# S5 outputs between the products of a light tile, another order of weight loads, the first band bias on ScalarE's queue

**Trace summary.** How to read it: one execution, slowest core, us unless ns; L and a number is a source line. 1 busy time by engine, 2 the same in 40 slices (tenths; PEclk the granted TensorE clock), 3 DMA queues, 4 the chain that set the end, 5 groups by cost and what they waited for, 6 DMA issues and landing times.

```text
span 761.8 us, 12437 instructions; the slowest of 8 cores (745.5 to 761.8 us)
## 1 busy us (share of the span) xinstructions
PE 731.5 (96%) x5302; PEld 706.4 (93%) x5302; DVE 275.0 (36%) x641; ACT 203.2 (27%) x362; POOL 169.8 (22%) x154
## 2 busy tenths in 40 slices
PE   8999989999899999999999999999999999799895
PEld 7888889999899999999999899999989999698795
DVE  4730582006280997830022107006034051333302
ACT  5785623122111112110102311211212202523222
POOL 1001372131213313312100323332522503000011
PEclk9999999999999999999999999999999999999998
DMA  8999432432405347352199554795595649998451
GB/s 230 308 302 272 137 112 71 152 115 80 153 29 177 87 149 215 109 192 83 22 302 297 177 166 108 215 208 195 127 249 165 151 145 257 315 321 270 137 171 63
DMA packets 54666, 133.97 MB, mean 176 GB/s; under 512 B 13844, under 2 KB 23188, under 8 KB 54068
## 3 DMA queue, kind: packets, MB, share of 16 engines
q1 hardware_dynamic: 37908, 113.58, 50.0%
q10 hardware_dynamic: 16704, 19.61, 8.7%
HBM read 119.24 MB, written 15.95 MB: 177 GB/s over the span
## 4 chain that ended last, share of the span: by engine, by line
PE 75%; DMA 9%; issue 3%; ACT 3%; SPq 3%; DVE 3%; POOL 2%; ACTq 2%; DVEq 0%; POOLq 0%
PE G L710 17%; PE G L727 14%; PE G L728 14%; PE G L729 14%; PE G L1117 6%; DMA xt<-x_tok 5%; DMA abias<-bias_p 2%; DMA wr<-w_all 2%; POOL su_ev L643 1%; SPq L487 1%; PE X L924 1%; POOL wparts L629 1%; ACTq L1298 1%; PE X L970 1%; PE X L840 1%
## 5 line engine op out<-in xcount | busy, mean ns | idle before, releaser
L727 PE MATMUL G<-xhi,wparts 128*128 128x400 f32 (+2 forms) x832 | 269.3, 324 | 7.6 <-POOL wparts L629 4.4
L729 PE MATMUL G<-xhi,wparts 128*128 128x400 f32 (+2 forms) x832 | 265.4, 319 | 0.0
L728 PE MATMUL G<-xlo,wparts 128*128 128x400 f32 (+2 forms) x832 | 265.3, 319 | 0.0
L727 PEld LDWEIGHTS G<-xhi,wparts 128*128 128x128 f32 x832 | 157.3, 189 | 13.9 <-POOL wparts L629 5.1
L728 PEld LDWEIGHTS G<-xlo,wparts 128*128 128x128 f32 x832 | 157.3, 189 | 0.0
L729 PEld LDWEIGHTS G<-xhi,wparts 128*128 128x128 f32 x832 | 157.0, 189 | 0.0
L629 POOL TENSOR_TENSOR wparts<-wr,wparts 128x1024 fp32r<-128x1024 f32 x34 | 83.1, 2445 | 258.0 <-ACT wparts L1177 258.0
L710 PE MATMUL G<-xs,wr 128*128 128x144 f32 (+1 forms) x928 | 124.0, 293 | 3.3 <-DMA wr<-w_all 3.3
L710 PEld LDWEIGHTS G<-xs,wr 128*128 128x128 f32 x928 | 121.0, 195 | 4.1 <-DMA wr<-w_all 3.9
L1177 ACT ACTIVATE wparts<-wr 128x1024 fp32r<-128x1024 f32 x37 | 39.1, 1058 | 136.1 <-PE G L729 136.0
L1845 DVE TENSOR_TENSOR Vt<-X,E 128x768 f32<-128x768 f32 x4 | 3.8, 956 | 136.7 <-PE X L924 136.7
(11 more groups left out here) (388 smaller groups left out, 807.1 us busy)
## 6 DMA issues: line engine op xcount, KB each, us to landing
wr<-w_all SPq DMA_DIRECT2D x107, 512.0 KB, 5.9
w_mid<-w_all SPq DMA_DIRECT2D x28, 512.0 KB, 8.6
w_late<-w_all SPq DMA_DIRECT2D x16, 512.0 KB, 8.6
xt<-x_tok SPq DMA_DIRECT2D x9, 512.0 KB, 13.9
xraw<-x SPq DMA_DIRECT2D x4, 800.0 KB, 20.8
xraw<-x SPq DMA_DIRECT2D x8, 384.0 KB, 9.8
xs<-x_tok SPq DMA_DIRECT2D x5, 512.0 KB, 13.4
s_outputs<-xt ACTq DMA_DIRECT2D x4, 576.0 KB, 3.9
```

What stands on the lines that cost most here:

```text
L727: mm(o, whi[:, kh, k % 8], xhi[r][:, k], start=(k == 0), stop=False)
L728: mm(o, whi[:, kh, k % 8], xlo[r][:, k], start=False, stop=False)
L729: return mm(o, wlo[:, kh, k % 8], xhi[r][:, k], start=False, stop=(k == KT - 1))
```

**Old kernel.**

- time, median of 3 runs: 764.96 us (763.41 to 858.76)
- profiled execution: time, span of its slowest core: 763.92 us, 761.8 us
- TensorE matmul busy: 731.5 us, 96% of the span
- VectorE, ScalarE, GpSimd busy: 36%, 27%, 22%
- chain that ended last: TensorE 75%, DMA 9%, issue 3%, ScalarE 3%, SyncE's queue 3%
- in that chain, the transfer of the band bias: 2%
- TensorE waiting for the band softmax (L970 <- L1902): 5.9 us in 4 waits, longest 4.2 us

**Task.**

```python
h = _rmsnorm(x, g)
(aq, ak, av, az, mq, mk, mv, mo, mz, mif, cb, cc, cx, cz, su, sz) = _split(h @ w_in)
ya = _band_attention_prompt(aq, ak, av, rel_bias)        # sample stream: with its cache
ym, ml_state = _mlstm(mq, mk, mv, gates, log_sigmoid(...), ml_state)
yc, conv_new = _short_conv(cb, cc, cx, conv_buf, conv_w)
ys, s5_re, s5_im = _s5(su, ...)     # x_t = A x_{t-1} + B u_t; y = gelu(C x + D u); y * sigmoid(y @ w_glu + b)
y = concat([silu(z) * yb for yb, z in ((ya, az), (ym, mz), (yc, cz), (ys, sz))])
x = x + y @ w_out
y_out = _rmsnorm(x, final_norm_g)
```

**Change tried.** In the part with past, the halves of both light tiles are asked for before the next heavy tile's second half. GpSimd makes the low part of the fourth heavy tile's first half before it scales the first two. The S5 outputs, four groups of four matmuls, are issued ahead of every fourth product of the first light tile (or of sz1) instead of all ahead of it; their semaphore rises with the last group. ScalarE evicts the first of two light tiles before `high_w(after, 1)` in the part with past, and before the gelu in the part with band; the second stays behind it. The last gelu moves behind the eviction of sz1. The first band bias is issued by ScalarE behind its last heavy eviction instead of by SyncE.

```diff
--- before.py
+++ after.py
@@ -68,7 +68,7 @@
     for tile, after in zip(tiles, tiles[1:] + [None]):
         lights = [[(t, 0), (t, 1)] for t in BESIDE.get(tile, ())]
         firsts, seconds = ([(after, 0)], [(after, 1)]) if after else ([], [])
-        for part in [firsts] + lights[:1] + [seconds] + lights[1:]:
+        for part in [firsts] + lights + [seconds] if tiles == WITH_PAST else [firsts] + lights[:1] + [seconds] + lights[1:]:
             order += part
     return order
 
@@ -582,7 +582,6 @@
                 if here == ("sz", 3, 1):
 
                     sp.wait_ge(bank_full, BAND_USED)
-                    sp.dma_start(abias[:, :, :], bias_of(0)).then_inc(ab_in, 16)
                     sp.dma_start(kT[:, :, :], k_cache_t).then_inc(cache_in, 16)
                     sp.dma_start(sbias[:, :], bias_s).then_inc(cache_in, 16)
                 if here == ("out", 0, 0):
@@ -670,10 +669,11 @@
             g.tensor_tensor(gx[:, :, 8:16], gw[:, :, :], gx[:, :, 0:8].bitcast(F), SUB).then_inc(gx_done, 1)
             low_w(HEAVY[2], 0)
             low_w(HEAVY[2], 1)
+            low_w(HEAVY[3], 0)
             scale(HEAVY[0])
             scale(HEAVY[1])
             for tile, after in zip(HEAVY[2:], HEAVY[3:]):
-                if after != WITH_BAND[0]:
+                if after != WITH_BAND[0] and tile != HEAVY[2]:
                     low_w(after, 0)
                 scale(tile)
                 if after == WITH_BAND[0]:
@@ -700,13 +700,15 @@
             mm = nc.tensor.matmul
             tr = nc.tensor.transpose
 
-            def light_half(tile, kh):
+            def light_half(tile, kh, quarter=None):
 
                 width, s = NX if tile[0] in ("cc", "cx") else NO, FIRST_SEGMENT[tile]
                 pe.wait_ge(*raw_loaded((tile, kh)))
                 if kh == 0:
                     pe.wait_ge(*bank_free(s))
                 for k in range(8 * kh, 8 * kh + 8):
+                    if quarter and k % 4 == 0:
+                        quarter(k // 4)
                     last = mm(G[:, s % 3, 0:width], raw((tile, kh))[:, k % 8], xs[:, k, NX - width:NX], start=(k == 0), stop=(k == KT - 1))
                 last.then_inc(light_done, 1)
 
@@ -714,13 +716,11 @@
                 for beside in BESIDE.get(tile, ()):
                     light(beside)
 
-            def light(tile, between=None):
+            def light(tile, quarter=None):
                 if tile == ("mq", 0):
                     pe.wait_ge(xs_done, 1)
-                light_half(tile, 0)
-                if between:
-                    between()
-                light_half(tile, 1)
+                light_half(tile, 0, quarter)
+                light_half(tile, 1, quarter)
 
             def three_products(o, kh, r, k):
 
@@ -924,18 +924,19 @@
                             last = mm(X[head_rows(a), bank, c0:c0 + NC], VT[:, ri, st, head_rows(a)], u8s[f % 2][:, 2 * st + a], start=True, stop=True)
                 last.then_inc(x5_mm, 1)
 
-            def s5_outputs(f):
-                pe.wait_ge(xs5_done, f + 1)
-                pe.wait_ge(tz_in, 16 * LC * (f + 1))
-                pe.wait_ge(pairs_in, 16 * f + 16)
-                for st in range(4):
-
-                    both = X[:, 3, 256 + 2 * NOC * st:256 + 2 * NOC * st + 2 * NOC]
-                    for ri in range(2):
-                        mm(both, Wc[:, ri, st, 1:LC + 1].rearrange("p j c -> p (j c)"), XS[:, ri, st].rearrange("p a n -> p (a n)"), start=(ri == 0), stop=False)
-                    for a in range(2):
-                        last = mm(both[:, NOC * a:NOC * a + NOC], Tz[:, 2 * st + a], u8s[f % 2][:, 2 * st + a, NC - NOC:NC], start=False, stop=(a == 1))
-                last.then_inc(y5_mm, 1)
+            def s5_outputs(f, st):
+                if st == 0:
+                    pe.wait_ge(xs5_done, f + 1)
+                    pe.wait_ge(tz_in, 16 * LC * (f + 1))
+                    pe.wait_ge(pairs_in, 16 * f + 16)
+
+                both = X[:, 3, 256 + 2 * NOC * st:256 + 2 * NOC * st + 2 * NOC]
+                for ri in range(2):
+                    mm(both, Wc[:, ri, st, 1:LC + 1].rearrange("p j c -> p (j c)"), XS[:, ri, st].rearrange("p a n -> p (a n)"), start=(ri == 0), stop=False)
+                for a in range(2):
+                    last = mm(both[:, NOC * a:NOC * a + NOC], Tz[:, 2 * st + a], u8s[f % 2][:, 2 * st + a, NC - NOC:NC], start=False, stop=(a == 1))
+                if st == 3:
+                    last.then_inc(y5_mm, 1)
 
 
             def band_scores(i):
@@ -1074,16 +1075,15 @@
                 if name == "av":
                     s5_inputs(i)
                 heavy_half(tile, 1)
-                if name == "ak" and i > 0:
-                    s5_outputs(i - 1)
-                lights(tile)
+                first, second = BESIDE[tile]
+                light(first, (lambda st: s5_outputs(i - 1, st)) if name == "ak" and i > 0 else None)
+                light(second)
                 if name == "ak":
                     s5_turn(i)
 
 
             light(("sz", 0))
-            s5_outputs(3)
-            light(("sz", 1))
+            light(("sz", 1), lambda st: s5_outputs(3, st))
             band_scores(0)
             light(("sz", 2))
             light_half(("sz", 3), 0)
@@ -1416,6 +1416,13 @@
                     evac_heavy(tile, (lambda: squares(range(13, 14)), lambda: squares(range(14, 16)), last_squares))
                 else:
                     evac_heavy(tile)
+                if n == 3:
+
+                    act.wait_ge(gate_dve, 4)
+                    fn(drow[:, :], drow[:, :], ACT.Exp).then_inc(gate_act, 1)
+                beside = BESIDE.get(tile, ())
+                if len(beside) == 2:
+                    evac_light(beside[0])
                 if after:
                     high_w(after, 1)
                 if n == 6:
@@ -1432,11 +1439,8 @@
                     squares(range(6, 8))
                 if n == 2:
                     store_heavy(WITH_PAST[1])
-                if n == 3:
-
-                    act.wait_ge(gate_dve, 4)
-                    fn(drow[:, :], drow[:, :], ACT.Exp).then_inc(gate_act, 1)
-                evac_lights(tile)
+                for t in beside[len(beside) // 2:]:
+                    evac_light(t)
                 if n in (7, 8):
                     keep_turns(n - 6)
                     load_bc(0, n - 5)
@@ -1471,18 +1475,21 @@
                 if tile == ("ak", 0):
                     act.wait_ge(turns_out, 128)
                 evac_heavy(tile)
+                if not after:
+                    act.dma_start(abias[:, :, :], bias_of(0)).then_inc(ab_in, 16)
                 if after:
                     high_w(after, 1)
+                evac_light(BESIDE[tile][0])
                 if name == "ak" and i > 0:
                     s5_gelu(i - 1)
-                evac_lights(tile)
+                evac_light(BESIDE[tile][1])
                 if name == "ak":
                     s5_turned(i)
 
             evac_light(("sz", 0))
             store_heavy(WITH_BAND[-1])
+            evac_light(("sz", 1))
             s5_gelu(3)
-            evac_light(("sz", 1))
             band_front(0)
             evac_light(("sz", 2))
             band_turned(0)
```

**Effect.** New time over old: 0.9871, so faster.

| | before | after |
|---|---|---|
| median, range | 765.18 us (763.41 to 858.76, 4 runs) | 755.63 us (753.03 to 780.18, 4 runs) |
| ratio after / before | | 0.9871, 95% interval 0.9827 to 0.9916 |
| profiled execution: time, span of its slowest core | 763.92, 761.8 us | 756.68, 754.4 us |
| mean span of its eight cores | 754.4 us | 749.0 us |

All ratios here leave out executions in which one die ran at a lower clock, which is why the ranges reach further than the ratios do. The change is worth 1.3%, about 9.9 us: more than its interval, less than 2%.

What follows compares the result with a forecast made beforehand. TensorE, busy 96% of the span, was taken to bound the kernel. Terms -8.9 - 3.4 - 1.6 + 9.5 + 1 = -3.4 us gave 761.5 us from 764.96, between 753.5 and 767.5.

Steps and rivals of the forecast that it cites:

- late copies: S5 inputs: copies behind 16 ScalarE issues end near 565; TensorE waits about 3 and 4 us, 2.5 us lower clock: +9.5 us.
- GpSimd's order: Past heavy tiles: low part ahead of two scalings removes a 2.8 us wait and about 1.3 us of half-speed products.
- Order of weight loads: Past heavy tiles: asking for both light tiles first removes 3.3 us of weight waits, perhaps 1.5 us of slower products.
- S5 outputs in pieces: Light tiles behind the S5 outputs: about 1.7 us of lower clock, seen twice, goes: -3.4 us.
- the wait for the eviction of a light tile: Around the S5 outputs: TensorE's wait for ScalarE's eviction of a light tile goes, -1.6 us.
- Last stretch: Bias lands earlier, but last gelu and issues stand behind a light eviction; band softmax starts no earlier: +1 us.
- its way to 770 us: Strongest way to slower: late copies cost 5 us each, clock falls behind each, last gelu holds up band scores.

**Why the prediction came out in its range, and which of its terms did not.**

The prediction was 761.5 us from 764.96, 3.4 us faster, in a range of 753.5 to 767.5. Measured were 755.63 us, a ratio of 0.9871, about 9.9 us faster. The way and the range held; the size did not, because one term of the sum, +9.5 us for late copies, did not come at all. That the range held is in part luck. Without that term the other terms as forecast make -12.9 us, or 752.1 us, which lies below the range. The other gains were too large as well: 13.9 us were forecast, 10.5 came on the mean core, and 5.0 us were lost elsewhere where 1 us was forecast.

**The main cause.** TensorE was busy 96% of the span before and after; what changed is that waits between its tiles, and the stretches at half its clock behind them, went away in three places. The means over eight cores of the two profiled executions are 4.5 us where GpSimd's low part of a heavy tile's weights now goes ahead of two scalings, 3.0 us where both light tiles' weights are asked for first, and 3.0 us around the S5 outputs. Against that stand 3.7 us lost around the band scores and the first output products, and 1.3 us in the middle, where a light tile now waits for its weights. That makes 5.4 us on the mean core and 7.4 us on the slowest. Of the three gains, the first is the one that an experiment shows in full, 3.7 us.

**GpSimd's order: right.** Forecast were a wait of 2.8 us and about 1.3 us of half-speed products. With the old order put back the wait returned at 2.8 us on all eight cores, and the stretch took 26.8 us instead of 23.1, 3.7 us against the 4.1 forecast. Over four traces with the old order the half-speed stretch of 3.4 us came on 21 of 32 cores, and never in four with the new one.

**Order of weight loads: right in kind, mis-sized.** Forecast were 3.3 us of waits and 1.5 us of slower products. The first pair of traces agrees on the slow cores. But the new order alone, in the kernel before, gave a ratio of 0.9986 (0.996 to 1.0012). Undone in the changed kernel it cost 1.3 us on the mean core up to the seventh heavy tile and gave back 1.0 us behind it. A light tile near 410 us waits 0.3 to 2.4 us for its weights on 26 of 40 cores with the new order, on 4 of 24 with the old; the prediction had no such term. The 3.3 us were those of the slowest core of one execution: four of its cores waited 3.0 to 4.4 us for such weights, the others 0.3 or less, and in a second trace of the same kernel one core waited 3.6 us and the others 0 to 1.9.

**S5 outputs in pieces: right in mechanism, the term too large for a typical core.** Forecast were 1.7 us where the clock fell, seen twice, 3.4 us. On the mean core it was 2.1 us in the first trace of before and 1.7 in the second. The interval around them took 19.5 us undisturbed and 21.2 with a half-speed stretch. It was lengthened in 29 of 96 cases with the outputs undivided and in none of 96 with them divided. With the outputs undivided, but ScalarE's new order, the kernel took 755.06 us, a ratio of 0.9925 (0.9901 to 0.9949), which is no slower than the 755.63 us of the changed one, measured apart from it: the clock is shown, its worth in the whole time is not. The Trainium skill, in "TensorE: Matmul & The Clock Gate", section "Why this matters for your kernels", names idle gaps between bursts of matmuls as what brings the clock down. The traces agree behind the 2.8 us wait for GpSimd, where it fell on 21 of 32 cores; behind the small matmuls it also fell to half while TensorE was recorded busy without a gap.

**Late copies of the S5 inputs: wrong, the step that failed.** The prediction expected new TensorE waits of 3 and 4 us and 2.5 us of lower clock, +9.5 us, because ScalarE would issue 16 transfers between the evictions of the two light tiles, and took 12.8 us for them from one tile of one core. After the change, core 4 behind ak2 (timeline: start us, us, engine, line):

```profile
539.18 0.29 ACT L1190 ACTIVATE u_first<-G 128x146 f32<-128x146 f32 x1 [6.12 <-PE G L712]
539.36 0.38 ACTq L1298 DMA_DIRECT2D u8b<-su_scratch  x1
539.50 1.28 ACT L1305 ACT_TABLE_LOAD   x1
...
540.79 0.29 ACT L1305 ACTIVATE xt<-X 128x144 f32<-128x144 f32 x1
...
543.15 6.04 ACTq L1310 DMA_DIRECT2D s_gelu<-xt  x8
...
549.90 0.60 ACT L1288 ACTIVATE VT<-X 128x512 f32<-128x512 f32 x1
```

The first issues run while the table loads and the gelu computes: counted from the heavy tile's second half, they begin 4.2 us later than before and not some 5. The 16 issues end 9.8 us after they began. The copies end at 550.50; the products that need them start at 551.09:

```profile
551.09 0.89 PE L924 MATMUL X<-u8a,VT 128*64 128x130 f32 x12
```

In the kernel before the same 16 issues took from 7.9 to 13.5 us, depending on core and tile; after the change 7.7 to 10.4 us. So the length of the issues was taken from near the worst case, and the new order had just enough room: on three cores the copies ended 0.05 to 0.2 us ahead of their products. It was a near miss rather than a wrong mechanism. With the outputs undivided, three cores did wait, 0.2, 0.9 and 1.3 us, and with the last gelu put first again one core did, 0.55 us. The other side of that order came as forecast: the wait for the eviction of a light tile, 1.6 us on the slowest core and 0.8 on the mean, is gone.

**Last stretch: the right direction, too small.** Forecast was +1 us, because the last gelu now stands behind a light eviction and the band softmax starts no earlier. It is +3.7 us between the first traces, +2.1 us against the second trace of before. Core 4 after the change:

```profile
631.05 0.29 ACT L1190 ACTIVATE u_last<-G 128x144 f32<-128x144 f32 x1 [7.20 <-PE G L712]
631.36 1.28 ACT L1305 ACT_TABLE_LOAD   x1
632.65 0.29 ACT L1305 ACTIVATE xt<-X 128x144 f32<-128x144 f32 x1
632.97 5.08 ACTq L1310 DMA_DIRECT2D s_gelu<-xt  x8
633.04 0.74 PE L956 MATMUL X<-ident,av 128*128 128x128 f32 x5 [2.03 <-issue]
...
635.79 1.23 DVE L1902 SCALAR_TENSOR_TENSOR aS<-X,abias 128x1024 f32<-128x1024 f32 x1 [15.17 <-PE X L962]
...
640.18 0.83 ACT L1325 ACTIVATE aS<-aS,ast 128x640 f32<-128x640 f32 x1
```

VectorE's first step is released by TensorE (L962) and no more by the bias, so the earlier bias does what it can. But the gelu stands behind the eviction of sz1 and its table load; the band scores, which need its bank, wait 2.03 us on this core and 2.0 on each of the others, and the exponentials start only behind its issues. That wait is the part of the loss which every core shows; the prediction had it only in its way to 770 us and not in the sum. One step further on, SyncE waits for the gelu's stores before it loads them back, and weights stand behind that load in its queue:

```profile
631.62 0.73 SPq L481 DMA_DIRECT2D w_mid<-w_all  x1
654.05 0.38 SPq L594 DMA_DIRECT2D gl<-s_gelu  x1
654.48 0.50 SPq L481 DMA_DIRECT2D w_mid<-w_all  x1
```

It issues no weights for 22 us, and TensorE waits 5.2 us for those of an output tile on this core, 2.3, 2.5 and 3.1 us on cores 1, 2 and 7. This hold is not new: in the two traces of before it lasted 8.5 to 17.3 us, against 19.2 to 21.7 after, and TensorE's waits for such weights were 1.0 and 2.2 us on the mean core, against 1.9. So it is not shown that the hold makes the stretch longer. With the gelu ahead of that eviction the wait of the band scores was gone and that for output weights 0.1 us on the mean, though SyncE's hold was still 17 to 20 us. The waits for the softmax rose from 2.2 to 4.4 us in their place, and the swap gave 1.7 us on the mean core. The Trainium skill, in "DMA: Bandwidth & Descriptors", section "Issuing engines are not separate DMA queues", says that issuing from several engines saves only the sequencer's time to start a transfer, "usually small relative to the DMA itself". The trace agrees for each transfer: on core 4 after the change, issuing one of the gelu's took 0.56 us in the median and its landing 12.7. Eight of them in a row still held ScalarE for 5.08 us there, and for 7.79 us on core 0 with the gelu first, and its next activation had to wait for them.

**Left open.** The bias on SyncE and the band tiles' gelu ahead of the light eviction were not tried one by one, nor was the gate exponential that the change also moved ahead. How the order of loads leads to the wait near 410 us is not shown. The changed kernel was not run again beside the experiments, so it can be compared with them only through the kernel before, which took 765.18 us beside it and 761.26 or 761.32 beside them.

**What to carry to other kernels.**

A wait in one trace of one core is a sample, and so is the length of a run of issues. Price a wait that another engine's fixed work causes (2.8 us on all eight cores, in every trace) in full, and one that a transfer's landing causes by its mean over cores and executions; then look whether it comes back further on, as 1.0 of 1.3 us did here. When a step is moved on an engine that also issues transfers, follow what its own next instructions and the other queues wait for. When a run of small matmuls is followed by a lower clock, spread them between larger ones: here that kept the clock up in 96 of 96 cases, though the whole time did not show it.

**What the runs showed of the hardware.**

- The granted clock fell to half in pieces of 3.4 us (sometimes two) behind a TensorE wait of 2.8 us on 21 of 32 cores, and behind 16 small S5 matmuls in 29 of 96 cases, with TensorE recorded busy throughout where it was looked at; with light products between each four of them, in 0 of 96.
- Interleaving small matmuls (128x36 and 128x18) with products of 128x146 saved no time by itself: 19.5 us either way.
- ScalarE's issue of 8 transfers took 3.7 to 7.1 us for 65 KB each and 3.7 to 8.7 us for 9 KB each, the same instructions on different cores and tiles.
